# Down stages of a two-FFN encoder layer: when operand tiles and residual rows are loaded, and what the first weight units wait for

## What was changed

Tiles are grouped in threes (`F_THREES`) and not by the weight units' fours, for their semaphores, for `PREPARE` and for the new `FETCH`. POOL now loads the tiles of stage `j + 1` during stage `j`: three at a time as PE begins each of the stage's first four units, where before it loaded those of stage `j + 2` as PE's last step with each tile of stage `j` ended. The residual rows come back as half rows, one or two at the start of a unit (`KEPT_BACK`), spread over units 0 to 13; `take_down` waits for them by finer groups. Six tiles of the first stage are asked for before the store of hidden block 20 and not after it. The loads of weight units from unit 1 on, and the splits of units 0 to 2, wait for earlier events of the up and gate stage.

```diff
--- before.py
+++ after.py
@@ -107,9 +107,12 @@
 SECOND = {"P6": "A11", "P7": "A21", "P3": "E1"}
 FIRST = {"P1": "A11", "P6": "E1", "P5": "E1", "P7": "A11", "P3": "E2", "P2": "A12", "P4": "A22"}
 SUBBED = [u for u, (j, _, _) in enumerate(DOWN_UNITS) if DOWN_ORDER[j] in SECOND]
+F_THREES = ((0, 1, 2), (3, 4, 5), (6, 7, 8), (9, 10))
 PREPARE = {(j, k): fs for j in range(NDOWN - 1)
-           for k, fs in (((2, (0, 1)), (3, (2, 3)), (4, (4, 5, 6)), (5, (7, 8, 9, 10))) if j == 0 else
-                         ((1, (0, 1)), (2, (2, 3)), (3, (4, 5)), (4, (6, 7)), (5, (8, 9, 10))))}
+           for k, fs in enumerate(F_THREES, 2 if j == 0 else 1)}
+FETCH = {(j, k): fs for j in range(NDOWN - 1) for k, fs in enumerate(F_THREES)}
+KEPT_BACK = {0: ((0, 1), (1, 1)), 1: ((2, 1), (3, 1)), 2: ((0, 0),), 3: ((1, 0),), 4: ((2, 0),), 5: ((3, 0),),
+             6: ((4, 0),), 7: ((4, 1),), 8: ((5, 0),), 9: ((5, 1),), 12: ((6, 0), (6, 1)), 13: ((7, 0), (7, 1))}
 STARTS = [DOWN_UNITS.index((j, (0, 1), F_GROUPS[0])) for j in range(NDOWN)]
 FINAL = {33: ["sums"], 36: [0], 37: [1], 38: [2], 40: [3], 42: [4]}
 FIRST_HALF = {22: (4, 5), 25: (6, 7), 28: (0, 1), 31: (2, 3)}
@@ -136,6 +139,11 @@
 def operand_at(i, j, f):
 
     return (i * NDOWN + j) * NFC + f
+
+
+def kept_group(k, h):
+
+    return f"{k // 2 * 2}_{h}" if k < DH else f"{k // 2 * 2}"
 
 
 def product_at(i, m, p):
@@ -285,7 +293,7 @@
             return HR[:, row, a:a + hw]
 
         def group_of(f):
-            return next(n for n, g in enumerate(F_GROUPS) if f in g)
+            return next(n for n, g in enumerate(F_THREES) if f in g)
 
         def hid_high(j, f):
             return (A_TILES, B_TILES)[j % 2][f][0]
@@ -361,10 +369,10 @@
         hidden_out = [sem(f"hidden_out{b}") for b in range(2)]
         kept = [[sem(f"kept{r}_{h}") for h in range(2)] for r in range(2)]
         x_scaled, x_summed, x_cast, x_left = (sem(n) for n in ("x_scaled", "x_summed", "x_cast", "x_left"))
-        hidden_in = [[sem(f"hidden_in{b}_{g}") for g in range(len(F_GROUPS))] for b in range(2)]
+        hidden_in = [[sem(f"hidden_in{b}_{g}") for g in range(len(F_THREES))] for b in range(2)]
         hidden_summed, sums_begun, sums_done = sem("hidden_summed"), sem("sums_begun"), sem("sums_done")
+        kept_in = {r: sem(f"kept_in_{r}") for r in ("0_1", "2_1", "0_0", "2_0", "4", "6")}
         second_loaded, less_second, chain_copied, chain_less = [sem(f"second_loaded{s}") for s in range(RING)], sem("less_second"), sem("chain_copied"), sem("chain_less")
-        kept_in = [sem(f"kept_in{k}") for k in range(KD // 2)]
         hidden_cast, hidden_left, step_done, down_taken = (sem(n) for n in (
             "hidden_cast", "hidden_left", "step_done", "down_taken"))
         xo_act, xo_dve = sem("xo_act"), sem("xo_dve")
@@ -459,7 +467,8 @@
                     if u == 0:
                         sp.wait_ge(low_left, product_at(i, NF - 2, "P4") + 1)
                     if u == 1:
-                        sp.wait_ge(low_left, product_at(i, NF - 1, "P4") + 1)
+                        sp.wait_ge(low_left, product_at(i, NF - 1, "P2") + 1)
+                        sp.wait_ge(sum_made, made_at(i, NF - 1, "S4") + 1)
                     if u == STARTS[1]:
                         sp.wait_ge(sums_done, 32 * NFC * (i + 1))
                     by_f = lambda v: v[:, 0:len(fs) * len(ds) * P].rearrange("p (c n) -> p c n", c=len(fs))
@@ -516,8 +525,6 @@
                 hw = (T - lo) // 2
                 m = f if DOWN_ORDER[j] in ("P1", "P5") else f + NFC
                 pool.wait_ge(hidden_out[m % 2], 80 * (i * NF // 2 + m // 2 + 1))
-                if j >= 2:
-                    pool.wait_ge(step_done, i * NSTEP + F_END[j - 2, f])
                 pool.dma_start(tile_f(hid_low(j, f))[:, 0:hw], operand[i][DOWN_ORDER[j]][f][:, 0:hw])\
                     .then_inc(hidden_in[j % 2][group_of(f)], 16)
 
@@ -560,27 +567,31 @@
                     pool.dma_start(down_sum[i]["E2"][f * P:(f + 1) * P, :], upper[:, 0:half_d], accum_op=ALU.add).then_inc(sums_done, 16)
 
                 for m in range(NF - 1):
+                    if m == NF - 2:
+                        pool.wait_ge(product_done, product_at(i, NF - 1, "P2") + 1)
+                        for f in range(6):
+                            operand_back(i, lo, 0, f)
                     store(m)
                     if 1 <= m <= NFC:
                         weights_add(m - 1)
                     if m < NFC:
                         weights_begin(m)
-                for after, fs in (("P2", (0, 1, 2, 3, 4, 5)), ("P6", (6, 7, 8, 9)), ("P5", (10,))):
+                for after, fs in (("P6", (6, 7, 8, 9)), ("P5", (10,))):
                     pool.wait_ge(product_done, product_at(i, NF - 1, after) + 1)
                     for f in fs:
                         operand_back(i, lo, 0, f)
-                pool.wait_ge(product_done, product_at(i, NF - 1, "P4") + 1)
-                for f in F_GROUPS[0]:
-                    operand_back(i, lo, 1, f)
                 store(NF - 1)
-                for ks, fs in (((0, 1), F_GROUPS[1]), ((2, 3), F_GROUPS[2]), ((4, 5, 6, 7), ())):
-                    for k in ks:
-                        pool.dma_start(H[:, k, lo:T], before[i][k][:, lo:T]).then_inc(kept_in[k // 2], 16)
-                    for f in fs:
-                        operand_back(i, lo, 1, f)
-                for j in range(2, NDOWN):
-                    for f in range(NFC):
-                        operand_back(i, lo, j, f)
+                for u, (j, _, _) in enumerate(DOWN_UNITS):
+                    fetch, kept_back = FETCH.get((j, u - STARTS[j]), ()), KEPT_BACK.get(u, ())
+                    if u == 0:
+                        pool.wait_ge(product_done, product_at(i, NF - 1, "P4") + 1)
+                    elif fetch or kept_back:
+                        pool.wait_ge(step_done, i * NSTEP + UNIT_END[u - 1])
+                    for f in fetch:
+                        operand_back(i, lo, j + 1, f)
+                    for k, h in kept_back:
+                        a = lo + h * hw
+                        pool.dma_start(H[:, k, a:a + hw], before[i][k][:, a:a + hw]).then_inc(kept_in[kept_group(k, h)], 16)
 
             for b in range(2):
                 pool.wait_ge(t_free[b], 6 - b)
@@ -1209,7 +1220,8 @@
                 def split_down(u):
                     slot = DOWN_SLOTS[u]
                     act.wait_ge(raw_loaded[slot], uses[slot].now(1) * 16)
-                    act.wait_ge(low_left, product_at(i, NF - 1, "P4") + 1)
+                    if u < RING:
+                        act.wait_ge(low_left, product_at(i, NF - 1, ("P5", "P3", "P4")[u]) + 1)
                     if u >= RING:
                         act.wait_ge(step_done, i * NSTEP + UNIT_END[u - RING])
                     if u in SUBBED:
@@ -1222,7 +1234,7 @@
 
                     g = group_of(f)
                     before_ = i * (4, 3)[j % 2] + j // 2
-                    act.wait_ge(hidden_in[j % 2][g], 16 * len(F_GROUPS[g]) * (before_ + 1))
+                    act.wait_ge(hidden_in[j % 2][g], 16 * len(F_THREES[g]) * (before_ + 1))
                     nc.scalar.activation(tile_r(hid_high(j, f))[:, 0:hw], tile_f(hid_low(j, f))[:, 0:hw], ACT.Copy).then_inc(hidden_cast, 1)
 
                 def copy_chain(d):
@@ -1848,9 +1860,11 @@
                     row = lambda k, h: by_bank(H[:, k, h])
                     chain = by_bank(UD[:, d, 0:hw])
                     dve.wait_ge(step_done, i * NSTEP + TILE_END[j, d])
-                    dve.wait_ge(kept_in[d // 2], 32 * (i + 1))
-                    if p in ("P6", "P5", "P7", "P4"):
-                        dve.wait_ge(kept_in[(d + DH) // 2], 32 * (i + 1))
+                    if p == "P1":
+                        dve.wait_ge(kept_in[kept_group(d, 1)], 32 * (i + 1))
+                    if p == "P5":
+                        dve.wait_ge(kept_in[kept_group(d, 0)], 32 * (i + 1))
+                        dve.wait_ge(kept_in[kept_group(d + DH, 0)], 64 * (i + 1))
                     if p == "P1":
                         dve.wait_ge(chain_copied, i * DH + d + 1)
                         ins = stt(row(d, second_half), chain, 0.5, row(d, second_half), ALU.mult, ALU.add)
```

## The program it belongs to

```python
def swiglu(x, w_gate, w_up, w_down):
    return (jax.nn.silu(x @ w_gate) * (x @ w_up)) @ w_down

h = h + 0.5 * swiglu(rmsnorm(h, ffn1_norm), ffn1_w_gate, ffn1_w_up, ffn1_w_down)
h = h + token_mixing(rmsnorm(h, mix_norm), ...)
h = h + 0.5 * swiglu(rmsnorm(h, ffn2_norm), ffn2_w_gate, ffn2_w_up, ffn2_w_down)
return rmsnorm(h, final_norm)[:, N_META:]
```

## The kernel as it stood

| what | value |
|---|---|
| time, median of 3 (lowest to highest) | 2594.01 us (2592.02 to 2599.81) |
| the profiled execution's own time | 2590.51 us |
| its span, granted TensorE clock | 2588.7 us, 0.966 |
| busy share of PE, DVE, ACT, POOL | 93%, 69%, 31%, 13% |
| chain that ended last: PE, DVE, DMA, issue | 78%, 12%, 4%, 3% |
| matmuls of the down stages (L794), XB with WH | 353.0 us busy, 56.7 us idle before them |
| weight load `WR<-in_ffn_w_down`, 512 KB | 4.9 us median to landing |
| tile load `XBF<-operand_P`, 324 KB | 6.4 us median to landing |

### Profiler output for the unedited kernel

One profiled execution on the slowest core, in us unless ns is written; L12 is line 12 of the kernel. 1 busy time (PEld: TensorE's weight loads), 2 busy tenths in 40 slices (PEclk: granted clock), 3 DMA queues, 4 the chain that ended last, 5 costly groups with the idle time before them and its releaser, 6 DMA issues.

```text
span 2588.7 us, 36831 instructions
## 1 busy us (share of the span) xinstructions
PE 2413.7 (93%) x15203; PEld 2296.7 (89%) x15203; DVE 1782.8 (69%) x2199; ACT 803.0 (31%) x1090; POOL 340.3 (13%) x563
## 2 busy tenths in 40 slices
PE   6899999998899999998999878979999999889898
PEld 6899999998899987887877757879999999889898
DVE  6866776765565558878788886397767776655664
ACT  6322222223323422333332433152222222233242
POOL 2121211114101000000000000102222111221100
PEclk8999999999999999999999988989999999989999
DMA  6445555449647321011011211305455454585642
GB/s 215 125 143 150 157 131 123 102 93 303 228 155 238 112 69 47 31 29 37 17 51 35 95 41 52 119 27 165 138 162 150 119 123 105 159 285 186 202 159 100
DMA packets 244133, 322.15 MB, mean 124 GB/s; under 512 B 13312, under 2 KB 196544, under 8 KB 243968
## 3 DMA queue, kind: packets, MB, share of 16 engines
q0 software_dynamic: 54192, 189.18, 24.8%
q1 hardware_dynamic: 189776, 130.63, 16.5%
HBM read 222.19 MB, written 120.64 MB: 132 GB/s over the span
## 4 chain that ended last, share of the span: by engine, by line
PE 78%; DVE 12%; DMA 4%; issue 3%; ACT 3%; POOL 0%; SPq 0%; DVEq 0%; ACTq 0%
PE PS L758 38%; PE PS L794 19%; PE PS L664 15%; DMA WLF<-in_ffn_w_down 2%; PE PS L842 1%; DVE COUT L2186 1%; DMA XBF<-operand_P 1%; DVE WL L1530 1%; DMA AR<-in_ffn_w_up 1%; DMA WLF<-down_sum_E 1%; ACT XB L1122 0%; DVE AF L2080 0%; DVE SC L2125 0%; DVE XEF L1693 0%; PE PS L868 0%
## 5 line engine op out<-in xcount | busy, mean ns | idle before, releaser
L758 PE MATMUL PS<-XB,AW 128*128 128x324 f32 (+1 forms) x5280 | 964.1, 313 | 21.5 <-DVE QT L1775 8.1
L758 PEld LDWEIGHTS PS<-XB,AW 128*128 128x128 f32 x5280 | 831.8, 190 | 23.2 <-issue 18.1
L794 PE MATMUL PS<-XB,WH 128*128 128x324 f32 (+1 forms) x1792 | 353.0, 320 | 56.7 <-DVE WL L1530 22.1
L794 PEld LDWEIGHTS PS<-XB,WH 128*128 128x128 f32 x1792 | 295.5, 196 | 59.8 <-DVE WL L1530 23.2
L758 PE MATMUL PS<-HR,AW 128*128 128x324 f32 (+1 forms) x1408 | 322.9, 310 | 0.0
L1530 DVE TENSOR_TENSOR WL<-WR,WH 128x1024 fp32r<-128x1024 f32 (+2 forms) x129 | 140.4, 1091 | 143.9 <-ACT WH L1218 99.4
L758 PEld LDWEIGHTS PS<-HR,AW 128*128 128x128 f32 x1408 | 237.7, 189 | 0.0
L664 PE MATMUL PS<-XH,WH 128*128 128x512 f32 (+2 forms) x864 | 228.6, 373 | 8.7 <-DVE T L2199 6.1
L664 PE MATMUL PS<-XL,WH 128*128 128x512 f32 (+2 forms) x864 | 219.1, 362 | 0.0
L664 PE MATMUL PS<-XH,WL 128*128 128x512 f32 (+2 forms) x864 | 218.4, 361 | 0.0
L794 PE MATMUL PS<-XB,WL 128*128 128x324 f32 (+1 forms) x896 | 211.1, 318 | 0.0
(11 more groups left out here) (298 smaller groups left out, 3221.7 us busy)
## 6 DMA issues: line engine op xcount, KB each, us to landing
operand_P<-QT POOLq DMA_DIRECT2D x110, 324.0 KB, 3.4
operand_P<-QT POOLq DMA_DIRECT2D x110, 320.0 KB, 3.2
AR<-in_ffn_w_gate SPq DMA_DIRECT2D x44, 512.0 KB, 3.9
AR<-in_ffn_w_up SPq DMA_DIRECT2D x44, 512.0 KB, 8.4
down_sum_E<-in_ffn_w_down POOLq DMA_DIRECT2D x88, 256.0 KB, 7.4
XBF<-operand_P POOLq DMA_DIRECT2D x56, 324.0 KB, 6.4
XBF<-operand_P POOLq DMA_DIRECT2D x56, 320.0 KB, 6.2
WR<-in_ffn_w_down SPq DMA_DIRECT2D x28, 512.0 KB, 4.9
```

Of the source, the lines that this page charges most:

```text
L758: mm = nc.tensor.matmul(PAIR[q_ % 3][:, q, 0:qw], w[:, slot, kk * P:(kk + 1) * P], x[:, q * qw:(q + 1) * qw], start=first, stop=kk == KH - ...
L794: mm = nc.tensor.matmul(bank[:, q, 0:qw], wt[:, slot, col:col + P], x[:, q * qw:(q + 1) * qw], start=opens, stop=last and wt is WL)
```

## On the chip

The kernel now needs 2.3% less time.

The changed kernel takes 2533.51 us (median of 4, 2532.25 to 2536.45) against 2593.02 us before: ratio 0.9769, 95% interval 0.9747 to 0.979, about 60 us. The profiled execution took 2534.45 us, its span 2532.5 us (before 2588.7), the granted clock 0.974 (before 0.966). Lines have moved by 11 or more: L794 is now L805.

What follows compares the result with a forecast made beforehand. The prediction took PE to bound the down stages, losing 56.6 us to waits with DMAs behind them; 47 us gained less 12 us for a new collision gave net 35 us, so 2559 us, range 2537 to 2583 us.

Steps and rivals of the forecast that it cites:

- Entry to the down stages: Down-stage entry: first tiles asked before a store and first splits freed remove 12 us of two 7.6 us waits.
- First stage: First down stage: spreading rows and tiles lands unit 7's second block well under 16.98 us, removing about 17 us of waits.
- Later stage starts: Starts of later down stages: 19.1 us of waits fall by about 12 us, no tiles being fetched in a stage's last two units.
- The collision in the middle of a stage: Unit 2, three stages per FFN: three tiles beside unit 4's second block overrun by some 2 us each, 12 us back.
- Low clock: PE in the down stages: shorter waits also spare some of the low clock, an estimated 6 us.
- The strongest way to a slower kernel: Six stage middles and ends per FFN: late tiles stall ACT and DVE 7 us each, 84 us, about 2630 us; slower 0.07.

## Looking back

### Why the prediction was wrong: right waits, a collision that hardly came, and the clock undervalued

The main cause of the gain is that the second weight blocks of the down stages (the loads that DVE subtracts from the raw weight in the P6, P7 and P3 stages) land in time: POOL's tiles and residual rows are no longer asked for just ahead of them. Their longest landing fell from 17.0 to 6.1 us, PE's waits in the down stages from 56.6 to 8.7 us. With the tiles alone back at their old times the kernel took 2574.2 us and lost 41 of its 60 us; asking for the same tiles just behind each block gave 2549.4 us. The forecast of 2559 us, with a lower end of 2537 us, had the right direction and too small a gain: 35 us where 60 were measured. Its terms:

- **Entry to the down stages, 12 us gone: right.** PE's two waits for the first low weights, 14.9 us together, are gone. With the entry alone changed the kernel gained 12 us (2582.7 us); with it alone undone it lost 12 us (2545.4 us).
- **First stage, 17 us of waits gone: right.** The waits behind the late second blocks, 15.4 us for output tiles and 7.2 us for low weights, are gone; 4.1 us for its first output tiles and 0.5 us for its operand tiles are there now, so 18.0 us went. Rows and tiles each suffice to spoil it: the second block of unit 7, the next stage's second weight unit, lands after 14.11 us with the rows in a burst, and after 14.87 us with the rows spread and the tiles at their old times. So the losses of parts undone (41, 14 and 12 us) come to more than the 60 us.
- **Later stage starts, 12 of 19.1 us gone: somewhat too small.** 3.0 us are left, so 16.1 went.
- **The collision in the middle of a stage, 12 us back: this step failed.** The forecast held that three tiles fetched as unit 2 of a stage begins would make the second block asked for then land after 7.28 us, so that with 4.5 us of DVE's work behind it PE would wait some 2 us in the middle of three stages of each FFN. The 7.28 us came from a block that was asked for behind tiles. Here SP asks at 739.11 us and POOL at 739.38 us; in the 2 us after SP asked POOL's queue moved nothing, and the block lands after 3.51 us. In the middles of these stages PE waits 1.1 us in all, 0.9 us of it once, in the P6 stage of the second FFN, where the block took 4.97 us and DVE 4.6 us behind it. So the path and DVE's share were right, as far as one case shows, and the landing was wrong: asked for together is not the same as asked for behind. Moving the same tiles from ahead of the blocks to behind them was worth 25 us.
- **Low clock, 6 us spared: mis-sized, 13.6 us.** PE's busy time fell from 2413.7 to 2400.1 us for the same matmuls; the down stages' alone fell from 568.8 to 553.2 us, and those elsewhere took 2.0 us more. These stretches (length, busy PE, then granted clock) follow the start of the P7 stage, before and after the change:

```profile
752.00:756.00 4.00, 3.47 (x13) 0.52 0.00 0
756.00:760.00 4.00, 4.00 (x29) 1.00 0.21 60
```

```profile
724.00:728.00 4.00, 2.72 (x19) 1.00 0.90 304
728.00:732.00 4.00, 3.86 (x26) 1.00 0.46 179
```

Before, PE waited 5.4 us and then did 13 matmuls in 3.47 us, at 0.52, close to the lower of its two levels, 1.2 GHz; at the 29 in 4 us of the next stretch they take 1.8 us, so the wait cost 1.7 us more than its length. After, a wait of 1.4 us is followed by the full 2.4 GHz. All ten waits of the down stages before (3.3 to 8.2 us) had such a stretch beside them, and two of about 2 us after; eight fewer at 1.7 us make 13.6 us, near what was measured. The Trainium skill (TensorE: Matmul & The Clock Gate, Part 1) says that the throttled state is the default and that activity releases it; the trace agrees, 0.52 and then 1.00.
- **Elsewhere, nothing expected: 5 us back in the profiled execution.** 47.9 us of waits and 13.6 us of clock make 61.5 us, and the span fell by 56.2. In token mixing, which the change does not touch, PE's wait at L828, now L839, grew from 13.9 to 19.5 us. With the tiles asked for behind the block it was 14.0 us, in the five other runs 18.1 to 18.2 us; why was not tried.

The strongest way to a slower kernel, tiles fetched one unit ahead that land as late as the burst did, did not come: ACT does wait for such tiles, 65 us in the down stages of the first FFN where it was 0.2 us, and DVE waits for ACT, but PE's waits stayed at 8.7 us. With the tiles asked for half a unit later that margin shrinks: 20.4 us of waits, 2545.8 us.

### What to carry to other kernels

When a late transfer sits in the chain, look at what was asked for in the few us ahead of it, on every queue; moving bulk loads from just ahead of the urgent one to just behind it can be worth much, here 25 us with the same loads. Take a landing time from the trace only together with what stood ahead of that transfer. When waits of PE go, count what the clock does after each: here 13.6 us of busy time went with 47.9 us of waits. The share is no constant: with the entry alone, 13.6 us of waits went and PE's busy time did not fall.

### What the runs showed of the hardware that was not expected

- The order of asking matters across two queues, and a lead of 0.3 us is enough: the same second block, on SP's queue, landed after 7.27 us with three tiles of 324 KB asked for on POOL's queue in the 2.4 us ahead of it and a fourth 0.3 us behind it, and after 4.24 us with four asked for from 0.3 us behind it on. The Trainium skill (DMA: Bandwidth & Descriptors, Queues, rings and completion order) says that an engine takes turns between its queues packet by packet. The trace agrees that the queues take turns, and shows long turns: in the changed kernel POOL's queue moved 0.21 MB and SP's 0.01 MB from 742.0 to 742.5 us, and 0.00 and 0.17 MB from 743.0 to 743.5 us. So a small lead counts: POOL's tiles there, asked for 0.3 us behind a block, move their first bytes 2.4 us after they were asked for, when most of the block has moved. In the 2 us after the block of 7.27 or 4.24 us was asked for, SP's queue moved 0.05 MB and POOL's 0.57 MB with tiles ahead, 0.19 and 0.23 MB with tiles behind. Part of the 7.27 us may be SP's own earlier weight load, itself late: it landed 1.9 us after the block was asked for, with tiles behind after 1.2 us. No run takes the two apart.
- With the loads spread, the early entry moved the low clock rather than ending it. Two stretches of the first FFN (length, busy PE, PEld, DVE, ACT, POOL, granted clock, DMA share, GB/s), first with the entry undone, then with the whole change:

```profile
608.00:612.00 4.00, 4.00 (x16) 4.00 (x16) 4.00 (x4) 1.78 (x3) 0.00 (x0) 0.50 0.68 198
628.00:632.00 4.00, 4.00 (x29) 4.00 (x28) 2.80 (x4) 3.58 (x6) 1.59 (x3) 1.00 1.03 386
```

```profile
608.00:612.00 4.00, 3.75 (x26) 3.52 (x25) 4.00 (x6) 1.74 (x3) 3.04 (x5) 1.00 0.71 183
628.00:632.00 4.00, 4.00 (x20) 4.00 (x20) 3.15 (x4) 1.93 (x3) 0.00 (x0) 0.64 1.04 388
```

With the entry undone the clock is at 0.50 behind the entry wait of 7.0 us and full at 628 us. With the whole change it is full at the entry and down behind a wait of 1.9 us for the first output tile. So PE was busy for 2401.1 and 2400.1 us over the span, and here the entry was worth its waits alone.
